# Entrance to the expert loop: one store semaphore per tile, and VectorE's first block in another order

**Profiler page.** How to read it: one execution, slowest core, us unless ns; L and a number is a source line. 1 busy time by engine, 2 the same in 40 slices (tenths; PEclk the granted TensorE clock), 3 DMA queues, 4 the chain that set the end, 5 groups by cost and what they waited for, 6 DMA issues and landing times.

```text
span 2023.0 us, 27655 instructions
## 1 busy us (share of the span) xinstructions
PE 1875.5 (93%) x8201; PEld 1248.6 (62%) x8201; DVE 1109.2 (55%) x1909; ACT 813.5 (40%) x1390; POOL 488.7 (24%) x457
## 2 busy tenths in 40 slices
PE   6998898999998999999998979999999999999991
PEld 3446556565663458876674447777777777777771
DVE  4786627134452242105223656777777777777764
ACT  3003425233452102216103125566656665666654
POOL 4541001001001230000006103344433443433340
PEclk9998999999998999999999989999999999999996
DMA  5374000000033013120203359989999999999975
GB/s 192 102 139 90 1 22 22 1 1 1 1 143 138 32 42 125 63 86 25 83 1 125 151 203 318 336 295 331 328 351 317 355 309 358 323 316 326 323 214 201
DMA packets 103802, 343.28 MB, mean 170 GB/s; under 512 B 21543, under 2 KB 51355, under 8 KB 78784
## 3 DMA queue, kind: packets, MB, share of 16 engines
q1 hardware_dynamic: 76592, 278.20, 36.8%
q0 software_dynamic: 24960, 59.98, 12.4%
q10 hardware_dynamic: 2192, 4.32, 0.6%
HBM read 301.38 MB, written 60.82 MB: 179 GB/s over the span
## 4 chain that ended last, share of the span: by engine, by line
PE 71%; DVE 12%; DMA 10%; ACT 4%; issue 2%; POOL 1%; SPq 0%; POOLq 0%; DVEq 0%; ACTq 0%
PE psum L1199 15%; PE psum L1219 10%; PE psum L855 10%; DMA acc<-arena,idx_out 8%; PE psum L1011 6%; PE psum L1058 4%; DVE arena L1671 4%; PE psum L1109 3%; PE psum L945 3%; PE psum L1047 3%; PE psum L884 3%; PE psum L913 3%; PE psum L828 2%; PE psum L1164 2%; DVE negm L1704 2%
## 5 line engine op out<-in xcount | busy, mean ns | idle before, releaser
L2008 DVE TENSOR_TENSOR gu_lo<-gu_w,gu_hi 128x1024 fp32r<-128x1024 f32 x296 | 343.1, 1221 | 146.6 <-ACT gu_hi L1540 146.6
L1540 ACT CAST gu_hi<-gu_w 128x1024 fp32r<-128x1024 f32 x296 | 288.9, 1059 | 7.5 <-issue 7.5
L855 PE MATMUL psum<-arena 128*128 128x512 f32 (+1 forms) x640 | 279.8, 597 | 8.1 <-issue 3.2
L1219 PE MATMUL psum<-arena 128*128 128x512 f32 x592 | 273.7, 605 | 1.2 <-ACT arena L1567 1.2
L1199 PE MATMUL psum<-gu_hi,xgT_hi 128*128 128x512 f32 x592 | 238.2, 402 | 1.2 <-DVE xgT_lo L1998 1.2
L1199 PE MATMUL psum<-gu_hi,xgT_lo 128*128 128x512 f32 x592 | 232.1, 392 | 0.0
L1199 PE MATMUL psum<-gu_lo,xgT_hi 128*128 128x512 f32 x592 | 231.8, 392 | 0.0
L800 POOL DMA_INDIRECT acc<-arena,idx_out x74 | 132.8, 1794 | 392.7 <-DMA acc<-arena,idx_out 328.2
L855 PEld LDWEIGHTS psum<-arena 128*128 128x128 f32 (+1 forms) x640 | 119.1, 188 | 159.8 <-issue 157.4
L1704 DVE TENSOR_REDUCE negm<-psum 128x1 f32<-128x256 f32 (+7 forms) x128 | 83.6, 667 | 226.7 <-PE psum L917 226.2
L1574 ACT COPY arena<-psum 128x1024 f32<-128x1024 f32 x74 | 75.1, 1015 | 263.8 <-PE psum L1219 194.1
(11 more groups left out here) (278 smaller groups left out, 2939.3 us busy)
## 6 DMA issues: line engine op xcount, KB each, us to landing
gu_w<-in_exp_wg SPq DMA_DIRECT2D x65, 1024.0 KB, 8.2
gu_w<-in_exp_wu SPq DMA_DIRECT2D x65, 1024.0 KB, 8.9
arena<-in_exp_wd SPq DMA_DIRECT2D x65, 1024.0 KB, 9.6
h_res<-arena SPq DMA_DIRECT2D x16, 512.0 KB, 2.6
arena<-h_res SPq DMA_DIRECT2D x16, 512.0 KB, 6.9
arena<-in_xkv SPq DMA_DIRECT2D x8, 1024.0 KB, 7.7
arena<-in_w_in SPq DMA_DIRECT2D x12, 512.0 KB, 6.9
arena<-in_x SPq DMA_DIRECT2D x8, 512.0 KB, 7.0
```

What stands on the lines that cost most here:

```text
L855: mm = nc.tensor.matmul(dst[0:m, HALF * half:HALF * half + HALF], w[:, k, c0:c0 + m], hT[:, k, HALF * half:HALF * half + HALF], start=(k = ...
L1219: mm = nc.tensor.matmul(wide[1][:, HALF * c:HALF * c + HALF], hT_exp[:, b, k, :], wd_w[b][:, k, HALF * c:HALF * c + HALF], start=(k == 0), ...
L1540: nc.scalar.copy(gu_hi[b][:, q // 2, U * (q % 2):U * (q % 2) + U], gu_w[b][:, q // 2, U * (q % 2):U * (q % 2) + U]).then_inc(gu_rounded, 1)
L2008: nc.vector.tensor_tensor(gu_lo[b][:, q // 2, cols_q], gu_w[b][:, q // 2, cols_q], gu_hi[b][:, q // 2, cols_q].bitcast(F32), ALU.subtract) ...
```

**Old kernel.**

| what | us |
|---|---|
| median of three runs (lowest, highest) | 2025.34 (2024.85, 2038.73) |
| the profiled execution's own time | 2024.73 |
| its span | 2023.0 |
| TensorE busy | 1875.5 (93%) |
| VectorE busy | 1109.2 (55%) |
| ScalarE busy | 813.5 (40%) |
| median of an `acc` store from issue to landing, and the longest | 2.7, 7.8 |
| one part of `split_weights` (L2008), mean | 1.22 |

**Task.**

```python
def moe_ffn(h, ...):
    # scores, groups, top 6: eidx and gate of each token
    # tokens sorted by expert, each expert's rows padded to blocks of 128
    def expert_block(args):
        rows, g, e = args
        xb = x_pad[rows]
        hb = jax.nn.silu(xb @ wg[e]) * (xb @ wu[e])
        return (hb @ wd[e]) * g[:, None]
    ...
    routed = zeros((t + 1, d)).at[buf_tok].add(yb)[:t]
    shared = (silu(xf @ sg) * (xf @ su)) @ sd
    return (routed + shared)
# h = layer_norm(DEEPNORM_ALPHA * h + ff, ln3_g, ln3_b)
```

**Change tried.** Each tile's store has its own semaphore, and GpSimd waits for the eight in turn. VectorE no longer waits for tiles 4 to 7 together. Its work for the first block is written out of line (`first_block_work`): the one-hot rows first, then each part of the weights after the store of its own tile, with the SwiGLU product between the third and the fourth part instead of behind the fourth.

```diff
--- before.py
+++ after.py
@@ -386,7 +386,7 @@
         rank_full, blk_full = sem("rank_full"), sem("blk_full")
         table_ready = sem("table_ready")
         hs_ready = sem("hs_ready")
-        acc_stored = [sem(f"acc_stored{n}") for n in range(5)]
+        acc_stored = [sem(f"acc_stored{t}") for t in range(NT)]
         h_stored = sem("h_stored")
         out_stored = sem("out_stored")
         gu_loaded = [[sem(f"gate_loaded{n}"), sem(f"up_loaded{n}")] for n in range(2)]
@@ -776,8 +776,8 @@
                 if j == 2:
                     pool.wait_ge(xt_full, 2)
                 gather_rows(j % 2, slice(2 * (j // 2), 2 * (j // 2) + 1), j + 1)
-            for n in range(5):
-                pool.wait_ge(acc_stored[n], 64 if n == 4 else 16)
+            for t in range(NT):
+                pool.wait_ge(acc_stored[t], 16)
             last_turn = pool.value_load(table[0:1, TURNS:TURNS + 1], min_val=MIN_TURNS - 1, max_val=MAX_TURNS - 1)
 
             def gather_ahead(b, i, moved):
@@ -1547,7 +1547,7 @@
                     for n in range(2):
                         copy_rows(0, n, n + 1)
                 act.wait_ge(mix_read, 2 * NT + t + 1)
-                act.dma_start(acc_dram[t], xnorm["2"][:, t, :]).then_inc(acc_stored[min(t, 4)], 16)
+                act.dma_start(acc_dram[t], xnorm["2"][:, t, :]).then_inc(acc_stored[t], 16)
             act.wait_ge(table_ready, 1)
             last_turn = act.value_load(table[0:1, TURNS:TURNS + 1], min_val=MIN_TURNS - 1, max_val=MAX_TURNS - 1)
             def activated(b, i):
@@ -2038,7 +2038,6 @@
                     split_weights(0, 0, (t - 3,))
                 if t == 6:
                     split_rows(0, 0)
-            dve.wait_ge(acc_stored[4], 64)
             last_turn = dve.value_load(table[0:1, TURNS:TURNS + 1], min_val=MIN_TURNS - 1, max_val=MAX_TURNS - 1)
 
             def hidden_rows(b, i):
@@ -2059,7 +2058,21 @@
                 dve.wait_ge(idx_full, 2 * i + b + 4)
                 frames(1 - b, bass.ds(2 * i + 2 * b + 2, 2))
 
-            block_work(0, 0, 5)
+            def first_block_work():
+
+                e = dve.value_load(table[0:1, STREAM1 + 1:STREAM1 + 2], min_val=0, max_val=N_EXP - 1)
+                dve.wait_ge(idx_full, 2)
+                one_hot(1, e, 5)
+                for q in range(GU_PARTS):
+                    if q == GU_PARTS - 1:
+                        hidden_rows(0, 0)
+                    dve.wait_ge(acc_stored[GU_PARTS + q], 16)
+                    split_weights(1, GU_PARTS, (q,))
+                split_rows(1, 2)
+                dve.wait_ge(idx_full, 4)
+                frames(1, slice(2, 4))
+
+            first_block_work()
             with dve.Fori(0, last_turn) as i:
                 next_bases(3 * i + 6)
                 block_work(1, i, 3 * i + 7)
```

**Effect.** Run time stayed within half a per cent, down by 0.35%.

The changed kernel took 2021.34 us (median of 20 runs, 2013.83 to 2025.72) against 2027.05 us of the kernel before in the same set of runs (20 runs, 2020.21 to 2038.73). The ratio is 0.9965 with a 95% interval of 0.9954 to 0.9976: 7.1 us faster, between 4.9 and 9.3. (The two medians alone differ by 5.7 us, a ratio of 0.9972, which lies in the same interval.) The profiled execution of the changed kernel has a span of 2018.9 us (2023.0 before).

A forecast was written before the change was run, and what follows sets the result against it. VectorE, held by the store of tile 7, was taken to bound the kernel between prologue and expert loop, with TensorE pacing the loop. 7 + 1.5 = 8.5 us off 2025.3 gave 2016.8, predicted as 2017 us, range 2012 to 2023.

The forecast's parts named there:

- 7 us earlier at the second block: Between prologue and expert loop: TensorE starts the second block's gate and up matmuls at 1199.5 instead of 1206.5, 7 us.
- the stores of tiles 4 to 6 had landed by about 1189: Before the second block: these stores are done by about 1189, so all VectorE's work but the last weight split can start earlier.
- The reloads of the second slot's weights: At the entrance: the same splits release these reloads, which move forward by about as much as the second block, 7 us.
- The store of tile 7 lands when it did: Before the second block: tile 7 landed at 1196.76; the fourth split was forecast at 1197 to 1198.2, after its landing.
- A shorter pause gives back about 1.5 us of clock: Second block's 24 matmuls: 8.52 us against the usual 5.47; a shorter TensorE pause returns 0 to 3 us, 1.5 in the sum.
- What is won at the entrance stays won: Expert loop: TensorE paces it, busy 100.00 of 100.00 us from 1400 to 1500, so most of the gain lasts.
- The way to no gain, DMA pacing the first blocks: First ten blocks: DMA engines pace them; time ends at 2026, or 2029 if a gather falls behind. No separate chance given.
- the earlier reloads delay the store: At the entrance, part of the way to no gain: earlier reloads compete with tile 7's store and the first scatters.
- The sum: Whole kernel: 7 us at the second block plus 1.5 us of clock, 8.5 us, taking 2025.3 to 2016.8.

The follow-up runs named there:

- two kernels with the old timing: Kernel before with eight semaphores and VectorE's old order, ratio 1.0002; changed kernel with its four waits ahead of the whole first block, ratio 0.9999.
- one with the new order but an unbroken pause of 5.8 us: Changed kernel with the SwiGLU product moved behind the fourth split, waits still tile by tile; ratio 0.9971 (0.9956 to 0.9986) against the kernel before.
- a second set: The changed kernel run again unaltered, against the kernel before on the same chip; ratio 0.9961 (0.9946 to 0.9976), median 2019.54 us.

**Why the prediction was right, and where it was off.**

**The main cause.** VectorE used to stand still until the last tile of the running sum had landed in HBM, and had 9.75 us of its own and TensorE's preparations behind that. The change fills the wait with the one-hot rows, three weight splits and the product, and leaves 2.6 us behind it. Taken from the start of the last running sum, the second block's gate and up matmuls began after 18.8, 19.6 and 18.5 us in three traces of the kernel before and after 10.8, 14.0 and 12.3 us in three of the changed kernel: 6.6 us earlier on the mean (19.0 less 12.4). With the four stores' wait put back ahead of all of VectorE's first block, in the new program, the gain was gone (ratio 0.9999, 0.9986 to 1.0013). With the new semaphores alone it never came (1.0002, 0.9986 to 1.0018). With only the early splits put back behind the stores it fell from 7.1 us to 2.6 us (0.9987, 0.9973 to 1.0002), and 6.2 us instead of 2.6 lay behind the landing.

**"7 us earlier at the second block": right.** 6.6 us on the mean of three traces each, 8.0 in the first pair. That the stores of tiles 4 to 6 had landed by about 1189 stands in no row that I gave for it. In that trace tile 6 landed at 1189.5, and in the changed kernel the three early splits ran without a wait, so nothing hung on it. The reloads of the second slot's weights went out 8.8 and 7.6 us earlier, counted from the last running sum, in the first pair, as forecast.

**"The store of tile 7 lands when it did": off, its time varies from run to run.** I let the fourth split begin at the landing time of the old trace, 7.8 us after the issue. The store took 7.0, 10.2 and 8.5 us in the changed kernel (7.8, 8.6 and 7.5 before), and each time VectorE waited for it: 0.8, 4.0 and 2.3 us. That spread is why the traces of the changed kernel differ by up to 3.2 us at the second block, and why one store took 7.0 us and another 10.2 is not shown. What makes the store slow is the weights that SyncE sends beside it: with those loads held back until the tile had landed, it took 3.5 us (one trace, against 6.6 to 10.2 in the ten with the loads), VectorE waited no more, the second block began after 9.9 us and the kernel had a ratio of 0.9947 (0.9929 to 0.9966). The Trainium skill says in "DMA: Bandwidth & Descriptors", section "Queues, rings and completion order", that each DMA engine takes turns between the queues it has work for. The traces agree as far as they go: 3.5 us with the loads held and 6.6 to 10.2 us beside 3 or 4 MB of them.

**"A shorter pause gives back about 1.5 us of clock": not shown.** The 24 matmuls of the second block took 8.5, 7.9 and 8.5 us before and 7.3, 7.4 and 8.1 us after, 0.7 us on the mean. But two kernels with the old timing had them in 7.2 and 7.1 us, one with the new order but an unbroken pause of 5.8 us in 7.4, and the one with the loads held also in 7.4, after a pause of only 1.90 us. In these traces the length of the pause does not tell how many matmuls run at half clock. The stated bounds of 0 to 3 us held, but the 1.5 us in the sum was about twice what was measured.

**"What is won at the entrance stays won": right.** TensorE was busy for 100.00 of 100.00 us in a window of the loop before and after, and from 1220 to 1800 us it idled for 1.1 us before and 0.0 after. From the end of the second block's 24 matmuls to the last down matmul it took 768.0, 769.1 and 767.6 us before and 766.2, 766.7 and 766.6 after. So nothing was given back, and 1.7 us more was gained that I had not forecast. With it go TensorE's waits for gathered rows: 0.5, 1.2 and 0.4 us in the three traces before, none in the three after. The other five traces show the same. With the semaphores alone, with all splits behind the stores and with the waits ahead of everything, TensorE waited 2.2, 1.3 and 0.5 us for gathered rows and this part took 771.3, 768.8 and 767.8 us. With the product last and with the loads held it never waited, and the part took 766.3 and 766.2. So in these traces late gathers go with splits that stand behind the landing, and this part is then 1 to 5 us longer; by which path the one leads to the other is not settled.

**The way to no gain, DMA pacing the first blocks: it did not happen.** The stretch from the last running sum to the last down matmul followed the entrance within 2 or 3 us, from 796.6 us in the kernel before (second block after 19.6 us) to 783.5 us with the weight loads held (9.9 us). That the earlier reloads delay the store, as I feared, is neither shown nor excluded: 7.0 to 10.2 us in four traces where they go out beside it, 6.6 to 8.6 us in six where they do not.

**The sum.** 8.5 us were forecast. The stretch gained 9.0 us on the mean of three traces each (795.5 less 786.5): 6.6 at the entrance, 0.7 in the second block's matmuls, 1.7 in the loop. The timed runs gave 7.1 us (4.9 to 9.3) and, in a second set, 7.9 (4.9 to 11.0, ratio 0.9961). That 8.5 lies so near 9.0 is in part luck: 1.7 us in the loop were not forecast, and they made up for 0.4 us too much at the entrance and 0.8 too much in the matmuls. The 2017 us became 2021.3 for two reasons: 1.7 us because the kernel before ran at 2027.05 us in that set and not at the 2025.34 us of its first three runs, and 2.8 us because the medians differ by 5.7 us and not by 8.5. It stayed inside the stated 2012 to 2023.

**What to carry to other kernels.**

When an engine waits for a store only because later work overwrites the stored buffer, order that work by what it really overwrites: first what needs none of it, then the parts whose tiles have gone, and only the last part behind the last store. What such a change is worth is the work that moves ahead of the landing, here 9.75 us shortened to 2.6 (less what the engine still waits for a late landing), and it lasts if the engine that paces the loop stays full. A store that ends a wait is worth its own look: it may be slow only because large loads that nobody needs yet were issued just ahead of it.

**What the runs showed of the hardware.**

- The median of a trace's eight stores of 512 KB landed 2.6 to 2.8 us after its issue. The last one took 3.5 us with the loads held, and 6.6 to 10.2 us in ten traces in which a load of 1 MB went out just ahead of it and 2 or 3 MB followed before it landed.
- TensorE's clock differs between executions of one program. After a pause at 130 us, 32 matmuls took 13.97 us at full clock in four traces and 15.67 us in seven, in which the granted clock fell to 1.2 GHz for a while (0.61 and 0.96 on the mean of the first two 4 us in the changed kernel's first trace, 1.00 in both in that of the kernel before). The pauses were 1.49 to 3.19 us in the four and 1.92 to 2.68 us in the seven. Each of the two programs had both. Before a later group of 64 matmuls the pause was 1.5 to 2.0 us in the four and 3.8 to 4.4 us in the seven, and that group took 14.05 us against 15.74 to 16.79; with it the loss is about 4 us at 180 us of the span. The Trainium skill, in "TensorE: Matmul & The Clock Gate", section "What's actually happening", says of the slow matmuls at a kernel's start that their number is "run-variable"; after a pause within the kernel these traces show the same.
- So two single traces can differ by 4 us or more in a part where the programs are the same (7.55 us here in the first pair, of which the slow groups explain about 4). Stretches that begin next to the change told more than the spans, which differed by 4.1 us in that pair while the stretch differed by 11.0.
